# Grouping whole-array TensorE steps, reordering folds, scores and softmax transposes in a hybrid decoder layer

## What was changed

It alters the list of steps and two banks; the arithmetic of each step stays. Mixing and values go by pairs (mix f, mix f+1, values f, values f+1), and the cut of x comes behind its mix. Absorbs of the next quarter of a set follow its predecessor at once, ahead of the own units between them. A step of TensorE that stands in `later` is no longer taken between own units of the front, only those of `OFF_ARRAY` are. The fold that is open is laid out ahead of a set's first absorbs and ahead of the last "weight" steps. The scores of a set come behind the own unit that ends its block (i == 7), no longer right behind the last akey. One own unit more stands before the drain (7 for 6), and the two last weight steps write two banks of their own, one unit earlier than before.

```diff
@@ -99,7 +99,7 @@
        for first, width in ((0, PAIR), (PAIR, BLK), (PAIR + BLK, BLK))])
 
 
-OWN_BEFORE = (5, 4, 4, 3, 3, 3, 6, 4, 4, 3, 6)
+OWN_BEFORE = (5, 4, 4, 3, 3, 3, 6, 4, 4, 3, 7)
 SET_UNITS = range(2, 2 + SETS * GROUPS)
 BEHIND = {
     ("in", 2): [("gate_pre",), ("conv", 0), ("conv", 1), ("gate_post",)],
@@ -110,6 +110,7 @@
     ("set", 1, 0): [None, ("weight", 0, 0), None, ("weight", 0, 1)],
     ("set", 1, 3): [("w_split", 0)],
 }
+OFF_ARRAY = ("gate_pre", "conv", "gate_post", "silu", "mq_conv", "mq_silu", "lam", "w_split")
 FIRST = {}
 for _n, _o in enumerate(OWN):
     FIRST.setdefault(_o[0], _n)
@@ -146,6 +147,11 @@
     return "fold0" if n < FIRST["abr"] else f"fold{n % 2}"
 
 
+def weight_bank(s, g):
+
+    return ("fold1", "aux1")[g] if s == LAST_SET else "fold0"
+
+
 def absorb_bank(k):
 
     return ("aux1", "fold1")[k % 2]
@@ -162,7 +168,7 @@
     def __init__(self):
         self.steps, self.units, self.turns, self.at = [], [], {}, {}
         self.release, self.counted, self.split_to = {}, 0, 0
-        self.later, self.unfolded = [], None
+        self.later, self.unfolded, self.in_front = [], None, False
         self.build()
         self.ring()
 
@@ -252,8 +258,10 @@
             self.counted += 1
             self.release[unit] = (None, self.counted)
 
-    def slot(self):
-
+    def slot(self, between=False):
+
+        if between and self.later and self.later[0] is not None and self.later[0][0] not in OFF_ARRAY:
+            return
         if self.later:
             step = self.later.pop(0)
             if step is not None:
@@ -278,7 +286,9 @@
         kind, weight, column, b, nk, width = OWN[n]
         for i in range(first, units_of(n) if end is None else end):
             self.add("own", n, i, unit=self.unit(weight, deep(n) * i, deep(n), column + b * width, width, 1 if kind in ("mq", "down") else 2))
-            if not self.fold_left():
+            if self.in_front:
+                self.slot(between=True)
+            elif not self.fold_left():
                 self.slot()
             if i == units_of(n) - 1 and kind != "down":
                 self.unfolded = n
@@ -311,28 +321,38 @@
         for k in range(GROUP * j, GROUP * (j + 1)):
             if k + AHEAD < GROUP * (j + 1):
                 self.absorb(s, k + AHEAD, unit)
+                self.slot()
             self.add("akey", s, k)
             if not self.fold_left():
                 self.slot()
-        if j == GROUPS - 1:
-            for t in reversed(range(NT)):
-                self.add("score", s, t)
+        if j < GROUPS - 1:
+            return self.open_unit(s, j + 1)
+
+    def open_unit(self, s, j):
+
+        self.units.append(("w_keys", s, j, 0, 0, 0))
+        unit = len(self.units) - 1
+        for k in range(GROUP * j, GROUP * j + AHEAD):
+            self.absorb(s, k, unit)
+        return unit
+
+    def scores(self, s):
+
+        for t in reversed(range(NT)):
+            self.add("score", s, t)
 
     def front(self):
 
-        taken = FIRST["q"] * 8
+        taken, unit, self.in_front = FIRST["q"] * 8, None, True
         for place, count in enumerate(OWN_BEFORE):
             head = 2 + place
             s, j = divmod(place - SET_UNITS.start, GROUPS)
-            unit = None
             for left in range(count, 0, -1):
                 if head < MH and left == min(count, SPLIT_AHEAD):
                     self.split(head * GROUPS + AHEAD)
-                if place in SET_UNITS and left == (3 if (s, j) == (1, 0) else 2):
-                    self.units.append(("w_keys", s, j, 0, 0, 0))
-                    unit = len(self.units) - 1
-                    for k in range(GROUP * j, GROUP * j + AHEAD):
-                        self.absorb(s, k, unit)
+                if place in SET_UNITS and j == 0 and left == (3 if s else 2):
+                    self.fold_left()
+                    unit = self.open_unit(s, j)
                 if place == 0 and left == count - 1:
                     self.add("x_sums")
                 if place == 0 and left == count - 3:
@@ -342,12 +362,14 @@
                 n, i = divmod(taken, 8)
                 self.own(n, i, i + 1)
                 taken += 1
-                if s == SETS and left == count - 2:
+                if s > 0 and j == 0 and i == 7:
+                    self.scores(s - 1)
+                if s == SETS and left == count - 1:
                     self.add("join", LAST_SET, 0)
                     self.add("join", LAST_SET, 1)
-                if s == SETS and left == 2:
+                if s == SETS and left == 3:
+                    self.fold_left()
                     self.add("weight", LAST_SET, 0)
-                if s == SETS and left == 1:
                     self.add("weight", LAST_SET, 1)
             if s == SETS:
                 break
@@ -355,11 +377,12 @@
             if head < MH:
                 self.key(head)
             else:
-                self.set_unit(s, j, unit)
+                unit = self.set_unit(s, j, unit)
             self.later += BEHIND.get(("after", head), [])
             if (s, j) == (LAST_SET, 2):
                 self.add("x_cut", 0)
                 self.add("x_cut", 1)
+        self.in_front = False
         return taken
 
     def drain(self):
@@ -399,13 +422,13 @@
         taken = self.front()
         self.drain()
         self.add("w_split", 1)
-        for f in range(KD + 2):
-            if f + 2 < KD:
-                self.add("x_cut", f + 2)
-            if f >= 2:
-                self.add("values", f - 2, unit=self.unit("w_values", f - 2, 1, 0, UNIT))
-            if f < KD:
+        for first in range(0, KD, 2):
+            for f in (first, first + 1):
                 self.add("mix", f)
+                if f + 2 < KD:
+                    self.add("x_cut", f + 2)
+            for f in (first, first + 1):
+                self.add("values", f, unit=self.unit("w_values", f, 1, 0, UNIT))
         self.add("mem_load")
 
         self.add("att_norm")
@@ -481,7 +504,7 @@
     "mweight": lambda p: [("fold0", True)],
     "absorb": lambda s, k: [(absorb_bank(k), True)],
     "akey": lambda s, k: [("key0", k == 0), ("key1", k == 0), ("aux0", k == 0)],
-    "weight": lambda s, g: [("fold0", True)],
+    "weight": lambda s, g: [(weight_bank(s, g), True)],
     "mix": lambda f: [(f"key{f % 2}", True), (f"aux{f % 2}", True)],
     "values": lambda k: [("fold1", k == 0), ("fold0", k == 0)],
     "att": lambda: [("key0", True)],
...
@@ -1049,11 +1074,12 @@
                 elif step == "weight":
 
                     s, g = numbers
-                    open_bank("fold0", key)
+                    name = weight_bank(s, g)
+                    open_bank(name, key)
                     pe.wait_ge(heads_ready, 2 * s + g + 1)
                     for j in range(NT - 2 * g):
-                        ins = nc.tensor.transpose(bank["fold0"][:, j * P:(j + 1) * P], joined[g][:, j * P:(j + 1) * P], ident[:])
-                    ins.then_inc(full["fold0"], 1)
+                        ins = nc.tensor.transpose(bank[name][:, j * P:(j + 1) * P], joined[g][:, j * P:(j + 1) * P], ident[:])
+                    ins.then_inc(full[name], 1)
 
                 elif step == "mix":
 
@@ -1430,7 +1456,8 @@
                         act.wait_ge(used["fold0"], at[("weight", 0, 1)]["fold0"] + 1)
                         wait_akey(act, LAST_SET, 2 * GROUP - 1)
                     else:
-                        act.wait_ge(used["fold0"], at[("weight", LAST_SET, 1)]["fold0"] + 1)
+                        act.wait_ge(used["fold1"], at[("weight", LAST_SET, 0)]["fold1"] + 1)
+                        act.wait_ge(used["aux1"], at[("weight", LAST_SET, 1)]["aux1"] + 1)
                     for heads in W_PARTS[late_heads]:
                         nc.scalar.activation(by_heads(wT_hi, heads), by_heads(wT, heads), ACT.Copy).then_inc(w_hi_ready, 1)
 
@@ -1517,13 +1544,14 @@
 
             def weigh_set(s, g):
 
+                name = weight_bank(s, g)
                 heads, last = slice(s * IN_SET, (s + 1) * IN_SET), 3 - 2 * g
                 for j in range(last + 1):
                     first = max(j, last - 1)
-                    src = bank["fold0"][:, j * P:(j + 1) * P].rearrange("p (e h j) -> p e h j", e=2, h=IN_SET)[:, first - last + 1:]
+                    src = bank[name][:, j * P:(j + 1) * P].rearrange("p (e h j) -> p e h j", e=2, h=IN_SET)[:, first - last + 1:]
                     dst = wT[:, W_AT[j]:W_AT[j + 1]].rearrange("p (s h j) -> p s h j", s=PARTS - j, h=MIXES)[:, first - j:last - j + 1, heads, :]
                     ins = ts(dst, src, rs_nat[:, j:j + 1], None, ALU.mult)
-                ins.then_inc(used["fold0"], 1)
+                ins.then_inc(used[name], 1)
 
             for step, numbers, banks, _ in steps:
                 key = (step,) + numbers
```

(8 more changed lines are left out.)

## The computation

```python
h = rms_norm(x, norm_mix[l])
z = h @ w_in[l]
aq, ak, av, mqk, mv, mo, mi, mf, ga, gm = split_cols(z)
att = diff_attention(...)        # 8 heads, two maps each, ALiBi, causal: w = p0 - lam * p1, then w @ v
hm = mlstm(...)                  # 4 heads, conv + silu before q and k
y = jax.nn.sigmoid(ga) * (att @ w_attn_br[l]) + jax.nn.sigmoid(gm) * (hm @ w_mlstm_br[l])
x = x + y @ w_out[l]
# cross attention over mem (CROSS_HEADS 4, N_MEM 256)
x = x + jnp.square(jax.nn.relu(rms_norm(x, norm_mlp[l]) @ w_up[l])) @ w_down[l]
return rms_norm(x, norm_final)
```

## The kernel as it stood

| | |
|---|---|
| time, median of 3 | 908.76 us (883.97 to 946.59) |
| profiled execution, its own time | 869.24 us |
| span of the profiled execution (slowest core) | 867.4 us |
| spans of the 8 cores | 862.7 to 867.4 us |
| TensorE busy | 741.7 us (86%) |
| VectorE, ScalarE busy | 184.2 us, 140.8 us |
| DMA moved by the core | 281.91 MB, mean 325 GB/s |
| queue of the stream, share of 16 DMA engines | 95.3% |

### One profiled run, no edit

The page is one execution under the profiler, slowest core; times in us unless marked ns, Lnnn a source line. Parts: engine busy times, 40 slices in busy tenths (PEclk is TensorE's granted clock), DMA queues, the critical chain, the costliest instruction groups (busy, mean ns, idle before and its releaser), DMA issues.

```text
span 867.4 us, 9368 instructions; the slowest of 8 cores (862.7 to 867.4 us)
## 1 busy us (share of the span) xinstructions
PE 741.7 (86%) x4086; PEld 400.5 (46%) x4086; DVE 184.2 (21%) x341; ACT 140.8 (16%) x236; POOL 10.0 (1%) x10
## 2 busy tenths in 40 slices
PE   8999999999988999979999999966666866666665
PEld 4455667757655888426455433311112311133333
DVE  4565741162153222251001211000000000000000
ACT  5434312131132222220001011000000100000000
POOL 1000000000000000030000000000000000000000
PEclk9999999999999999999999999999999999999999
DMA  8999989999999968999999999999999999999995
GB/s 277 330 342 344 332 282 306 340 314 328 326 341 345 316 218 263 320 340 342 347 325 340 339 347 330 344 340 344 336 339 342 343 342 337 343 344 340 337 342 195
DMA packets 39928, 281.91 MB, mean 325 GB/s; under 512 B 4432, under 2 KB 4944, under 8 KB 5968
## 3 DMA queue, kind: packets, MB, share of 16 engines
q1 hardware_dynamic: 39456, 278.96, 95.3%
q10 hardware_dynamic: 432, 2.36, 0.9%
HBM read 280.78 MB, written 0.52 MB: 324 GB/s over the span
## 4 chain that ended last, share of the span: by engine, by line
PE 58%; DMA 36%; DVE 2%; SPq 1%; ACT 1%; issue 1%; ACTq 0%
DMA ring<-w_stream 35%; PE acc L913 22%; PE key L1041 6%; PE fold L1095 3%; PE key L1145 3%; PE key L1161 3%; PE aux L1025 2%; PE key L978 2%; PE key L980 2%; PE key L979 2%; PE fold L1025 2%; PE acc L910 2%; PE aux L1041 1%; PE aux L1076 1%; PE aux L1075 1%; PE aux L1077 1%
## 5 line engine op out<-in xcount | busy, mean ns | idle before, releaser
L913 PE MATMUL acc<-ring,hid 128*64 128x256 f32 (+1 forms) x768 | 125.6, 458 | 67.3 <-DMA ring<-w_stream 65.1
L913 PE MATMUL acc<-ring,normT 128*64 128x512 f32 (+1 forms) x576 | 125.1, 575 | 35.4 <-DMA ring<-w_stream 35.4
L913 PEld LDWEIGHTS acc<-ring,hid 128*64 128x64 f32 x768 | 51.2, 136 | 136.6 <-DMA ring<-w_stream 99.0
L913 PEld LDWEIGHTS acc<-ring,normT 128*64 128x64 f32 x576 | 38.3, 136 | 116.8 <-issue 61.0
L913 PE MATMUL acc<-ring,h_own 128*64 128x512 f32 x384 | 89.7, 608 | 0.0
L913 PEld LDWEIGHTS acc<-ring,h_own 128*64 128x64 f32 x384 | 25.8, 138 | 47.3 <-issue 46.3
L1330 ACT ACTIVATE part<-acc 128x512 f32<-128x512 f32 (+1 forms) x17 | 9.9, 584 | 226.2 <-PE acc L913 226.2
L1902 DVE TENSOR_TENSOR y_rows<-acc,x_rows 128x256 f32<-128x256 f32 (+1 forms) x3 | 1.5, 513 | 190.6 <-PE acc L913 190.6
L1655 DVE TENSOR_TENSOR relu<-relu,rs_own 128x512 f32<-128x512 f32 x8 | 5.5, 693 | 147.8 <-ACT relu L1347 147.8
L1041 PE MATMUL key<-xg_hi,q_hi 128*128 128x512 f32 (+2 forms) x96 | 33.8, 352 | 0.0
L1095 PE MATMUL fold<-ring,mixed 128*64 128x128 f32 (+1 forms) x384 | 31.1, 312 | 0.0
(11 more groups left out here) (278 smaller groups left out, 875.8 us busy)
## 6 DMA issues: line engine op xcount, KB each, us to landing
ring<-w_stream SPq DMA_DIRECT2D x255, 1024.0 KB, 27.8
x_raw<-x_all SPq DMA_DIRECT2D x4, 1024.0 KB, 14.0
x_nat<-x_rows SPq DMA_DIRECT2D x4, 1024.0 KB, 7.0
memg<-mem_all ACTq DMA_DIRECT2D x2, 1024.0 KB, 15.0
ring<-w_stream SPq DMA_DIRECT2D x2, 512.0 KB, 31.2
x_ext<-x_own SPq DMA_DIRECT2D x1, 608.0 KB, 19.0
choice<-tables SPq DMA_DIRECT2D x1, 274.0 KB, 27.4
distance<-tables SPq DMA_DIRECT2D x1, 256.0 KB, 28.6
```

Of the source, the lines that this page charges most:

```text
L913: ins = nc.tensor.matmul(bank[acc][e * TOK:(e + 1) * TOK, 0:half], src[:, k, :], w[:, e * half:(e + 1) * half], start=k == 0, stop=k == nk ...
```

## Timing with the edit

New time over old: 1.0061, so slower.

The change made the kernel a little slower. Timed anew beside it, the kernel before took 874.47 us (median of 12), the changed one 878.66 us (median of 12); the ratio is 1.0061, with a 95% interval from 1.0050 to 1.0073, so 5.3 us more. Executions in which the cores of one die show a lower granted clock and the time is some per cent longer are left out of the ratio. The 908.76 us that stood ahead of the prediction were a median of three widely spread runs. The profiled executions lie 9.4 us apart (spans 867.4 and 876.8 us), because the profiled one of the kernel before (869.24 us) is itself 5 us under the median of that kernel; the profiled one of after (878.63 us) is at its median.

A forecast was written before the change was run, and what follows sets the result against it. It took the weight stream as the bound over most of the span, but TensorE where the change acts. Terms of 2.4, 3, 3.9 and 2.4 us were put at about 10, 8 at the end: 899 us, between 864 and 930.

The forecast's parts named there:

- the side steps: Steps of the mLSTM branch given new places in the front; the prediction gave this no term and no size.
- The step from TensorE to the end: TensorE time saved before about 355 us lets transfers start sooner; of about 10 us, 8 reach the end.
- evictions of a pair hide: In the mixing, evictions of a pair should hide, no longer standing behind the cut of x; no size.
- The changeovers: Between values (128x64 tiles) and mixing (128x128): eight fewer changes there and back at 0.3 us each give 2.4 us.
- Ten fewer changeovers in the front: Ahead of the mixing, a guess of ten fewer changes of tile shape on TensorE, 3 us.
- The waits for the own sum and for the low part of the weights: Folds ahead of scores remove most of one wait, 3.9 us; two own units cover the first mix's wait, 2.4 us.
- The scores that end later: Later scores stall last weights, splitting and first mix some 6 us; time near 914 us; slower by over 2%: 0.11.
- The size: End time of the whole kernel: 899 us, between 864 and 930, with 0.65 for within 2%.

## Looking back

### Why the prediction was wrong

**The main cause.** The change made the kernel 0.6% slower because it took side steps of the mLSTM branch out of the stretches between own units, and put them between the absorb of a query chunk and the akey that this chunk's query split waits for. There their eviction on VectorE is queued behind a query split that waits for that akey, so the next side step stands on TensorE: 10.2 us idle from 100 to 165 us where there was none, a granted clock of 0.50 in two parts of it, the eviction that frees four ring slots at 162 us for 138, and 181 GB/s for 307. Taking out the one line that makes the place behind the absorb brought the changed kernel from 1.0061 to 0.9929 of the time of the kernel before, first mix at 267.1 us for 286.2. The two placing rules alone, on the kernel before, took 1.0202 of its time, with 9.9 us idle and 180 GB/s. Allowing the side steps between own units again, with the place behind the absorb kept, gave 0.9900, and both edits together 0.9831. So, over the kernel with both edits, neither half of the new placing makes the loss alone (6 to 9 us each), both together do (20 us). Of the 19.1 us by which the changed kernel's first mix is later than without the place behind the absorb, the idle is 10.2 us and the lower clock, by an estimate from busy time and granted clock in windows of 5 us, 9.0 us. How much of the lost time went by TensorE's delay and how much by the late slots was not separated: they came together.

**The step that failed: the side steps.** The prediction summed what leaves TensorE's path (about 10 us, 8 at the end) and named the scores as the danger. It forecast about 1% less time, and 0.6% more was measured. It put the new places of the side steps at nothing, without a reason, though the diff showed them and each is a link in a chain over two more engines. What stood there was 10.3 us of waits of TensorE where there were none, and about 9 us more by the lower clock. For every step moved, the question is what stands ahead of its eviction in VectorE's order, not only what stands ahead of its matmul on TensorE.

**The step from TensorE to the end.** It was forecast that 8 of 10 us saved would reach the end, since the stream waits for slots while the values steps run. Right as far as the kernel before goes, but one-sided: the stream is also lost by slots given back late. With the four slots held back 20.6 us and TensorE undisturbed, the kernel took 15.9 us more, about what the bytes missing up to 360 us cost at 340 GB/s (5.3 MB or 15.6 us on the profiled cores, 4.6 MB or 13.5 us as the mean of all eight). The placing alone, put into the kernel before, was 5.9 MB behind there as a mean (106.8 for 112.7 MB), or 17.4 us, and took 17.7 us more. The changed kernel moves 332 GB/s in the mixing (255 before), but it had lost 8.2 MB ahead of it and got back 4.6. That evictions of a pair hide came out: TensorE shows no wait in the mixing.

**The changeovers.** Forecast: 2.4 us from eight fewer changes between 128x64 and 128x128 weight tiles in the mixing. Measured from the first mix to the last values matmul of the two traces: 2.2 us. In the timed runs with the pairs alone the kernel took 4.5 us less (3 to 6), and what lies beyond 2.2 us is open. The Trainium skill (TensorEngine Tiling (Array Packing), section Key Properties) says that changing the tiling mode drains TensorE. The rows agree in kind: the first 128x128 matmul behind 128x64 ones takes 0.44 us, the third 0.34 us, in both kernels.

**Ten fewer changeovers in the front, 3 us.** A guess, and somewhat high. Ahead of the first mix the traces of TensorE show 61 changes between 64 and 128 columns of the weight tiles before and 49 after, so six fewer there and back; at the prediction's own 0.3 us that is an estimate of 1.8 us. The rule against side steps between own units gives one or two of them (52 changes without it). With and without that rule, the place behind absorbs gone in both, the first mix is at 267.1 and 267.9 us, 0.8 us apart, but the kernel with the rule takes 0.9929 of the time of the kernel before and without it 0.9831. What the early absorbs save was not measured alone.

**The waits for the own sum and for the low part of the weights.** Right: the 3.9 and 2.4 us are gone. Their gain shows once the placing is mended: with the place behind the absorb taken out the first mix is 5.7 us earlier than before, with an own unit more ahead of it (1.8 us, half of the 3.65 us that the 16 matmuls of two units take). With the 2.2 us of the pairs that is 9.7 us, for the forecast 10. The terms themselves add up to 11.7 us, which the prediction rounded down without saying how; that 9.7 comes so near is in part luck. At the end that kernel took 6.2 us less than the kernel before, for the forecast 8. So the gains were there, and a cost that was not in the sum outweighed them.

**The scores that end later.** Named as the strongest way to a slower end, 6 us at the first mix. It did not come: TensorE shows no wait at the changed kernel's first mix, where it waited 2.4 us before. The end was slower, but by another way.

**The size.** 899 us with a range of 864 to 930 took its level from three runs with a median of 908.76; the median of twelve is 874. That the range held 878.66 is its width and not the argument. The profiled execution, at 869.24 us, was the better level, and it stood in the table beside them.

### What to carry to other kernels

When a step is moved on one engine, walk its reader's queue too: a bank is free when its eviction is reached in the reader's order, and an instruction ahead of it that waits for a later matmul closes a loop through the first engine. In a kernel that a stream bounds, count bytes by window and not busy time: what was not moved while slots were held is lost here unless the stream still has a stall ahead of it to give up. And a side chain whose end frees buffers belongs where it ends earliest, even if it costs TensorE some changeovers: here the rule that saves some of them brought the first mix 0.8 us forward and took 0.6 to 1% more time.

### What was not expected of the hardware

Idle in short pieces was followed by the lower clock. From 110 to 115 us TensorE was busy for 2.9 of 5 us, and from 120 to 125 us its granted clock was 0.50 (1.2 GHz) though it was busy for 3.94 of 5 us; one akey that began at full clock and fell in it took 3.3 us (115.6 to 118.9) where the one before took 2.2 us (109.4 to 111.6). The lower clock thus made the hole deeper than the waits alone: 10.2 us of idle, and first mixes 19.1 us apart.

Not every such wait was followed by it. In the kernel before, TensorE waited 2.36 us just ahead of its first mix and went on at full clock; with the pairs alone it waited 2.35 us at the same place and fell to 0.50.

```profile
274.00:276.00 2.00, 2.00 (x16) 2.00 (x15) 0.00 (x0) 0.13 (x1) 0.00 (x0) 1.00 1.02 340
```

```profile
274.00:276.00 2.00, 2.00 (x8) 2.00 (x8) 0.00 (x0) 0.58 (x1) 0.00 (x0) 0.50 0.98 365
```

The first row is of the kernel before, the second of the kernel with the pairs alone. This is also why the size of a gain read from one trace has to be held against the timed runs.
